# Gather stage: two groups of experts multiplied within the last query chunk, scores in two PSUM banks in turn, gather slots dealt in another order

## The chip, the core and the metric

The kernel is one program for one core of a Trainium2 chip. The metric is device time in microseconds (us), the median of several runs. Four engines compute: TensorE (PE) multiplies into eight PSUM banks, VectorE (DVE), ScalarE (ACT) and GpSimd (POOL). SyncE (SP) and POOL issue transfers, which 16 DMA engines carry.

## The reference, cut to what matters

Two transformer blocks over 512 tokens of width 1024. The change touches the last part alone, a PEER layer: for each token, eight heads each choose 16 of 16,384 experts by two lists of keys, and the chosen 128 experts (one row of `u` and one row of `v` each) are applied.

```python
q = (h @ w_q).reshape(B, S, 8, 256)
s1, s2 = q[..., :128] . keys1, q[..., 128:] . keys2
v1, i1 = top_k(s1, 16); v2, i2 = top_k(s2, 16)
vals, c = top_k(v1[..., :, None] + v2[..., None, :], 16)
expert = i1[c // 16] * 128 + i2[c % 16]
gate = softmax(vals)
act = gelu(einsum('td,ted->te', h, u_tab[expert]))
out = x + einsum('te,ted->td', gate * act, v_tab[expert])
```

## The kernel before, in words

The 512 tokens are four tiles `t` of 128 tokens, one token to a partition. Function `peer` (from L2723) is the last stage. It has two overlapping parts.

The query part multiplies `h` by `w_q` in four chunks `c` of 512 columns. Weights are loaded in halves (raw), split by ACT (L225) and DVE (L230) into a high and a low part, and multiplied in three passes (L288); one half of a chunk is 48 matmuls. After the first two tiles of chunk `c`, PE computes the scores of chunk `c-1` (`scores`, L2921) into the four banks `pa[:, 0..3]`, called work_banks in the trace, one bank for each token tile, and ACT copies them out (L3059, for the last chunk L3068). DVE finds the best keys and pairs of two heads of tile 0 per chunk (`top_head`, L2764 to L2777), and `experts` turns them into row numbers `eidx`. The scores of the last chunk, heads 6 and 7, come after all projections.

The gather part handles 4 tiles x 128 experts in groups of `GE` = 4. One gather (L2758, an indirect DMA issued by POOL) brings the joined `u` and `v` rows of one expert for each of 128 tokens, 1 MB, into one of `PRE` = 16 slots; slot numbers run with the experts, 0 to 15 and again. The slots lie in tiles that other work has to give up first: slot 7 and 8 in the raw weight tiles, 9 to 12 free when the first half of the last chunk is multiplied, 13 to 15 when all of it is. From the seventeenth gather on, POOL waits on `v_used`, which PE counts up when it is done with the slot's expert. For a group, DVE takes the dot products of the `u` rows with `h` (`scores_of`, L2974, four instructions with an accumulator read each), ACT applies Gelu (L3093), DVE multiplies by the gate (L2993), ACT makes four diagonal matrices (L3074), and PE multiplies the `v` rows by these (`weigh`, L2881, two products for each expert that the trace shows as four matmuls). `h` for this is placed into PSUM by `place_rows` (L2986): tile 0's copy goes to `pa[:, 2:4]`, and its sums to `pa[:, 0:2]`, so both must be empty of scores. In groups 1 and 3 of tile 0 DVE also does `top_head` for heads 6 and 7, and in group 5 `experts(0, 4)`.

The order on every engine is written by hand and runs in order. DVE before the gather part, at L3007: sixteen empty instructions, then `place_rows(0)`, then group 0, group 1, head 6, group 2 and so on.

## Time and profile before

| | us |
|---|---|
| median of 3 runs | 3196.71 (3194.85 to 3198.69) |
| the profiled execution | 3194.21 |
| its span | 3192.4 |
| last query product to first gather-part product | from 1905.1 to 1913.3 |
| gather part, from its first dot product | 1907.7 to the end |

All times below are microseconds from the start of the span. A row of a timeline gives start, duration, engine, line and operation, out and in, and in brackets how long the engine was idle before and what ended that. Read the gather part by its transfers first, then by who releases them.

### The profile page before, as it was taken

What the parts mean: (1) busy time and instruction counts of PE and PEld (TensorE: products, weight loads), DVE (VectorE), ACT (ScalarE), POOL (GpSimd) and SP (SyncE); (2) the same over time, 40 slices, a digit from 0 to 9 for tenths busy, and PEclk for the clock granted to TensorE, in tenths of its full rate; (3) what the DMA queues carried; (4) which work ended last, traced back from release to release, by engine and by line L of the source; (5) the groups of instructions that cost most, each with busy time, mean ns of one, the idle gap of its engine ahead of it and who ended that gap; (6) DMA issues with size and microseconds to landing.
All of it is one profiled execution on the core that took longest, in us unless ns stands there. A gap on an engine that the chain in (4) does not pass through costs nothing. (4 is left out here: it accounts for less than half of the span.)

```text
span 3192.4 us, 29218 instructions
## 1 busy us (share of the span) xinstructions
PE 2806.0 (88%) x10768; PEld 1854.4 (58%) x10768; DVE 1844.1 (58%) x3601; ACT 904.7 (28%) x1684; POOL 738.2 (23%) x724
## 2 busy tenths in 40 slices
PE   6999999999899989999999989777778778777878
PEld 5888587766677667889877873333333333333333
DVE  4772535343543556455634478777777777777554
ACT  3122223343346736432422332111111111111111
POOL 0000200000110514254000124333333333333331
PEclk7999999999999999999999999989998988899898
DMA  6494164521445574543623369999999999999997
GB/s 245 157 319 179 53 236 140 184 106 40 158 158 185 153 231 170 205 146 106 225 85 120 146 250 392 422 422 422 422 421 422 421 422 421 422 421 422 422 422 294
DMA packets 190583, 844.96 MB, mean 265 GB/s; under 512 B 17124, under 2 KB 19428, under 8 KB 123879
## 3 DMA queue, kind: packets, MB, share of 16 engines
q0 software_dynamic: 73728, 536.90, 40.5%
q1 hardware_dynamic: 116712, 306.18, 27.9%
q8 instruction: 86, 1.41, 0.2%
q14 instruction: 57, 0.47, 0.0%
HBM read 830.44 MB, written 146.80 MB: 306 GB/s over the span
## 5 line engine op out<-in xcount | busy, mean ns | idle before, releaser
L230 DVE TENSOR_TENSOR weights_low<-weights_raw,weights_high 128x2048 fp32r<-128x2048 f32 x108 | 250.5, 2320 | 424.2 <-ACT weights_high L225 414.9
L288 PE MATMUL proj_banks<-h_low,weights_high 128*128 128x512 f32 x896 | 356.1, 397 | 28.1 <-DVE weights_low L230 9.1
L225 ACT CAST weights_high<-weights_raw 128x2048 fp32r<-128x2048 f32 x108 | 206.0, 1907 | 608.4 <-PE proj_banks L288 586.1
L288 PE MATMUL proj_banks<-h_high,weights_low 128*128 128x512 f32 x896 | 350.6, 391 | 0.0
L288 PE MATMUL proj_banks<-h_high,weights_high 128*128 128x512 f32 x896 | 350.6, 391 | 0.0
L3093 ACT ACTIVATE coef<-dots 128x4 f32<-128x4 f32 x127 | 26.1, 205 | 810.0 <-DVE dots L2974 810.0
L3074 ACT ACTIVATE sig<-shape_consts,coef 128x128 f32<-128x128 f32 x512 | 163.7, 390 | 249.9 <-DVE coef L2993 249.9
L288 PEld LDWEIGHTS proj_banks<-h_low,weights_high 128*128 128x128 f32 x896 | 169.4, 189 | 66.4 <-issue 22.4
L288 PEld LDWEIGHTS proj_banks<-h_high,weights_low 128*128 128x128 f32 x896 | 169.7, 189 | 36.5 <-issue 1.9
L288 PEld LDWEIGHTS proj_banks<-h_high,weights_high 128*128 128x128 f32 x896 | 169.3, 189 | 35.8
L288 PE MATMUL proj_banks<-weights_high,h_low 128*128 128x512 f32 x448 | 177.2, 395 | 0.0
L288 PE MATMUL proj_banks<-weights_high,h_high 128*128 128x512 f32 x448 | 174.4, 389 | 0.0
L288 PE MATMUL proj_banks<-weights_low,h_high 128*128 128x512 f32 x448 | 174.3, 389 | 0.0
L2758 POOL DMA_INDIRECT rows_over_parts<-joined_rows,eidx x128 | 122.3, 956 | 218.7 <-PE work_banks L2881 106.4
L2881 PE MATMUL proj_banks<-rows_over_parts,sig 128*128 128x512 f32 x256 | 131.0, 660 | 41.8 <-ACT sig L3074 41.8
L2881 PE MATMUL work_banks<-rows_over_parts,sig 128*128 128x512 f32 x256 | 131.2, 662 | 40.1 <-ACT sig L3074 40.1
L2881 PE MATMUL proj_banks<-sig 128*128 128x512 f32 x192 | 96.1, 639 | 38.7 <-ACT sig L3074 38.7
L2881 PE MATMUL work_banks<-weights_raw,sig 128*128 128x512 f32 x128 | 80.3, 762 | 54.8 <-ACT sig L3074 54.8
L2758 POOL DMA_INDIRECT sig<-joined_rows,eidx x96 | 90.9, 946 | 153.3 <-PE proj_banks L2881 78.0
L2881 PE MATMUL proj_banks<-weights_raw,sig 128*128 128x512 f32 x128 | 77.4, 738 | 49.8 <-ACT sig L3074 49.8
L2881 PEld LDWEIGHTS proj_banks<-rows_over_parts,sig 128*128 128x128 f32 x256 | 52.6, 211 | 117.6 <-issue 63.1
L2881 PEld LDWEIGHTS work_banks<-rows_over_parts,sig 128*128 128x128 f32 x256 | 53.1, 212 | 115.6 <-issue 63.7
(515 smaller groups left out, 5843.3 us busy)
## 6 DMA issues: line engine op xcount, KB each, us to landing
joined_rows<-in_peer_u_dram SPq DMA_DIRECT2D x64, 1024.0 KB, 7.2
joined_rows<-in_peer_v_dram SPq DMA_DIRECT2D x64, 1024.0 KB, 7.2
weights_raw<-in_w_in_dram SPq DMA_DIRECT2D x36, 1024.0 KB, 5.1
weights_raw<-in_ret_w_in_dram SPq DMA_DIRECT2D x24, 1024.0 KB, 5.2
ret_gate<-in_mod_w_dram SPq DMA_DIRECT2D x20, 1024.0 KB, 12.1
weights_raw<-in_fox_w_in_dram SPq DMA_DIRECT2D x16, 1024.0 KB, 5.5
weights_raw<-in_ret_w_out_dram SPq DMA_DIRECT2D x8, 1024.0 KB, 5.2
weights_raw<-in_peer_w_q_dram SPq DMA_DIRECT2D x8, 1024.0 KB, 6.3
```

The lines of the kernel that those rows point to most:

```text
L225: nc.scalar.copy(whi[h][:, :, :], raw[h][:, :, :]).then_inc(high_ready[h], 1)
L230: nc.vector.tensor_tensor(wlo[h][:, :, :], raw[h][:, :, :], whi[h][:, :, :].bitcast(F32), ALU.subtract).then_inc(w_split[h], 1)
L288: last = nc.tensor.matmul(out_tile, lhs, rhs, start=(start and j == 0), stop=(stop and j == 2))
L2758: return nc.gpsimd.indirect_dma_start(out=to, out_offset=None, in_=joined, in_offset=bass.IndirectOffsetOnAxis(ap=eidx[:, t, k:k + 1].bitc ...
L2881: last = nc.tensor.matmul(sums(t, half), diag[:, g % SETS, e, :], v_row(g % SETS, e)[:, half * CW:(half + 1) * CW], start=(g == 0 and e == 0),
L3074: nc.scalar.activation(diag[:, n_of % SETS, e, :], ident, ACT.Copy, scale=coef[:, n_of % SETS, e:e + 1]).then_inc(diag_ready, 1)
L3093: nc.scalar.activation(coef[:, g % SETS, :], dots[:, g % SETS, :], ACT.Gelu).then_inc(gelu_done, 1)
```

## The change

Two groups (`EARLY` = 2, experts 0 to 7 of tile 0) are moved out of the gather part into the last query chunk. DVE scales `h` in SBUF (`xr`) and takes their eight dot products ahead of heads 4 and 5; ACT makes their diagonals in `hot`; PE multiplies group 0 between the two halves of the last chunk and group 1 between that chunk and its scores. For this the banks `pa[:, 0:2]` must be free of scores, so that all scores use banks 2 and 3 in turn. `place_rows(0)` then only copies. Experts 13 to 16 take slots 0 to 3, experts 17 to 19 take the late slots 13 to 15, and from expert 20 on the sixteen slots go round. The empty instructions that count up `v_used` (PE) and `dot_done` (DVE) move to the start of the stage.

```diff
+        EARLY = 2
+        ALONE = 13
+        h_scaled = sem("peer_h_scaled")
...
+            def diag_of(n_of, e):
+                return diag_early[:, n_of, e, :] if n_of < EARLY else diag[:, n_of % SETS, e, :]
...
+            def slot_of(n):
+
+                if n < ALONE:
+                    return n
+                if n < PRE + GE:
+                    return n - ALONE if n < ALONE + GE else n - GE
+                return slot_of((n - GE) % PRE + GE)
...
-                            pe.wait_ge(kt_read, 4) if c == 0 else pe.wait_ge(sc_ready, 4 * (c - 1) + t + 1)
+                            pe.wait_ge(kt_read, 4) if c == 0 and t < 2 else pe.wait_ge(sc_ready, 4 * c + t - 1)
                             for f in range(4):
                                 m = 4 * c + f
-                                last = nc.tensor.matmul(pa[:, t, f * P:(f + 1) * P], qt[:, f, t * P:(t + 1) * P],
+                                last = nc.tensor.matmul(pa[:, 2 + t % 2, f * P:(f + 1) * P], qt[:, f, t * P:(t + 1) * P],
...
+                    for e in range(PRE):
+                        nc.tensor.nop().then_inc(v_used, 1)
                     project_half(pe, 0, 0, parts)
...
+                        if c == n - 1:
+                            weigh(pe, 0, 0)
                         project_half(pe, c, 1, parts)
+                    weigh(pe, 0, 1)
                     scores(n - 1)
...
+                    for e in range(PRE):
+                        nc.vector.engine_nop().then_inc(dot_done, 1)
                     for c in range(n):
                         split_second(low, c)
                         if c == n - 1:
                             softmax(0, 0)
+                            dve.wait_ge(h_loaded[0], 16)
+                            nc.vector.tensor_scalar_mul(xr[:, :], xr[:, :], roots[:, 0:1]).then_inc(h_scaled, 1)
+                            dve.wait_ge(h_scaled, 1)
+                            for g in range(EARLY):
+                                scores_of(0, g, by=xr[:, :])
+                            for g in range(EARLY):
+                                weights_of(0, g)
...
-                            scores_of(t, g)
+                            if t or g >= EARLY:
+                                scores_of(t, g)
                             if t == 0 and g < 8:
-                                weights_of(t, g)
+                                if g >= EARLY:
+                                    weights_of(t, g)
                                 if g in (1, 3):
                                     top_head(0, 6 + g // 2)
...
+                        else:
+                            for n_of in range(EARLY):
+                                coefficients(n_of)
+                            for n_of in range(EARLY):
+                                act.wait_ge(coef_ready, n_of + 1)
+                                diagonals(n_of)
...
+                        if use_of[k] > 1:
+                            pool.wait_ge(v_used, PRE + k + 1 - (ALONE if k < PRE + GE else PRE))
+                        elif slot_of(k) in freed:
+                            pool.wait_ge(*freed[slot_of(k)])
+                        gather_pair(pair(k), k // HK, k % HK).then_inc(loaded_sem(k), 16)
```

What stands in a row on PE at the end of the query part. proj_banks rows (L288) are the projection, rows of L2921 (L2944 after) the scores, rows of L2881 (L2904 after) `weigh`. Before:

```order
L288 MATMUL proj_banks<-h_high,weights_high 128x512
L2921 MATMUL work_banks<-peer_keys_t,sig 128x128 x16
L2881 MATMUL work_banks<-u_rows_first,sig 128x512 x4
L2881 MATMUL work_banks<-sig 128x512 x6
L2881 MATMUL work_banks<-x_res,sig 128x512 x4
L2881 MATMUL work_banks<-weights_raw,sig 128x512 x4
L2881 MATMUL work_banks<-rows_over_split,sig 128x512 x4
L2881 MATMUL work_banks<-rows_over_parts,sig 128x512 x8
L2881 MATMUL work_banks<-rows_over_split,sig 128x512 x2
```

After, between the halves of the last chunk, and then at its end:

```order
L288 MATMUL proj_banks<-h_high,weights_low 128x512
L288 MATMUL proj_banks<-h_high,weights_high 128x512
L2904 MATMUL work_banks<-u_rows_first,peer_hot 128x512 x4
L2904 MATMUL work_banks<-sig,peer_hot 128x512 x4
L288 MATMUL proj_banks<-h_low,weights_high 128x512
L288 MATMUL proj_banks<-h_high,weights_low 128x512
L288 MATMUL proj_banks<-h_high,weights_high 128x512
```

```order
L288 MATMUL proj_banks<-h_high,weights_low 128x512
L288 MATMUL proj_banks<-h_high,weights_high 128x512
L2904 MATMUL work_banks<-sig,peer_hot 128x512 x2
L2904 MATMUL work_banks<-x_res,peer_hot 128x512 x4
L2904 MATMUL work_banks<-weights_raw,peer_hot 128x512 x2
L2944 MATMUL work_banks<-peer_keys_t,sig 128x128 x16
L2904 MATMUL work_banks<-weights_raw,sig 128x512 x2
L2904 MATMUL work_banks<-rows_over_split,sig 128x512 x4
```

Products of four experts now stand between the halves, and products of the next four ahead of the scores, which were the first thing after the projection.

What stands in a row on DVE around `place_rows(0)` (the write of work_banks from x_row; ISA rows are the dot products and their accumulator reads, x16 the empty instructions). Before:

```order
L2768 MAX_INDEX peer_cidx<-peer_vals,peer_cand 128x8
L3007 ISA x16
L2986 TENSOR_SCALAR work_banks<-x_row,shape_consts 128x512 x2
L2974 ISA u_rows_first,dots<-u_rows_first,work_banks 128x1024
L2974 ISA dots 128x1
L2974 ISA u_rows_first,dots<-u_rows_first,work_banks 128x1024
L2974 ISA dots 128x1
L2974 ISA sig,dots<-sig,work_banks 128x1024
L2974 ISA dots 128x1
L2974 ISA sig,dots<-sig,work_banks 128x1024
```

After:

```order
L2824 TENSOR_TENSOR egate<-egate,peer_den 128x64
L3000 TENSOR_SCALAR x_row<-x_row,shape_consts 128x1024
L2982 ISA u_rows_first,dots<-u_rows_first,x_row 128x1024
L2982 ISA dots 128x1
L2982 ISA u_rows_first,dots<-u_rows_first,x_row 128x1024
L2982 ISA dots 128x1
L2982 ISA sig,dots<-sig,x_row 128x1024
```

```order
L2774 MAX_INDEX peer_cidx<-peer_vals,peer_cand 128x8
L3032 COPY work_banks<-x_row 128x512 x2
L2770 MAX peer_v<-peer_sc 128x8
L2771 MAX_INDEX peer_i<-peer_v,peer_sc 128x8
L2772 MATCH_REPLACE peer_sc<-peer_v,peer_sc 128x128
```

```order
L2773 MAX peer_vals<-peer_cand 128x8
L2774 MAX_INDEX peer_cidx<-peer_vals,peer_cand 128x8
L2982 ISA weights_raw,dots<-weights_raw,work_banks 128x1024
L2982 ISA dots 128x1
L2982 ISA rows_over_split,dots<-rows_over_split,work_banks 128x1024
```

The dot products with x_row stand in the query part. After `place_rows(0)` comes the search of head 6 (MAX to MAX_INDEX), twelve rows of it left out here, and only then the first dot product of group 2.

The gathers on POOL, before and after, from expert 7 on (x2 is two gathers):

```order
L2758 DMA weights_raw<-joined_rows,eidx 128x2048 x2
L2758 DMA rows_over_split<-joined_rows,eidx 128x2048 x2
L2758 DMA rows_over_parts<-joined_rows,eidx 128x2048 x4
L2758 DMA rows_over_split<-joined_rows,eidx 128x2048
L2758 DMA u_rows_first<-joined_rows,eidx 128x2048 x2
L2758 DMA sig<-joined_rows,eidx 128x2048 x3
L2758 DMA x_res<-joined_rows,eidx 128x2048 x2
```

```order
L2764 DMA weights_raw<-joined_rows,eidx 128x2048 x2
L2764 DMA rows_over_split<-joined_rows,eidx 128x2048 x2
L2764 DMA rows_over_parts<-joined_rows,eidx 128x2048 x2
L2764 DMA u_rows_first<-joined_rows,eidx 128x2048 x2
L2764 DMA sig<-joined_rows,eidx 128x2048 x2
L2764 DMA rows_over_parts<-joined_rows,eidx 128x2048 x2
L2764 DMA rows_over_split<-joined_rows,eidx 128x2048
L2764 DMA sig<-joined_rows,eidx 128x2048
```

The slots in u_rows_first and sig come after thirteen gathers and no longer after sixteen; the late slots follow them.

## Rows read from the trace of the kernel before

**Rows 1.** The page: DMA rate in 40 slices of the span, and the gathers' queue.

```profile
GB/s 245 157 319 179 53 236 140 184 106 40 158 158 185 153 231 170 205 146 106 225 85 120 146 250 392 422 422 422 422 421 422 421 422 421 422 421 422 422 422 294
...
q0 software_dynamic: 73728, 536.90, 40.5%
```

**Rows 2.** Windows of 5 us: busy time of engines, TensorE clock, DMA share, GB/s.

```profile
core 0: us, PE busy (x) PEld busy (x) DVE busy (x) ACT busy (x) POOL busy (x), PEclk, DMA share, GB/s
1875.00:1880.00 5.00, 5.00 (x24) 4.14 (x23) 4.66 (x11) 3.93 (x4) 0.00 (x0) 1.00 0.02 3
...
1910.00:1915.00 5.00, 1.72 (x2) 0.84 (x3) 4.73 (x12) 1.48 (x5) 0.00 (x0) 0.50 0.40 162
1915.00:1920.00 5.00, 5.00 (x9) 2.11 (x8) 4.56 (x18) 1.48 (x5) 1.25 (x2) 0.68 0.14 23
1920.00:1925.00 5.00, 5.00 (x13) 2.26 (x12) 4.72 (x16) 0.00 (x0) 2.66 (x4) 1.00 0.96 356
1925.00:1930.00 5.00, 5.00 (x12) 2.03 (x12) 4.73 (x10) 1.14 (x5) 2.66 (x4) 1.00 0.98 375
```

**Rows 3.** Timeline of POOL: gathers of experts 16 and 24.

```profile
1917.82 0.94 POOL L2758 DMA_INDIRECT u_rows_first<-joined_rows,eidx  x1 [13.73 <-PE work_banks L2881]
...
1931.77 0.94 POOL L2758 DMA_INDIRECT weights_raw<-joined_rows,eidx  x1 [0.85 <-PE work_banks L2881]
```

**Rows 4.** Timeline of DVE: softmax's end, `place_rows`, group 0, group 1, group 2, `experts(0, 4)`.

```profile
1883.24 0.22 DVE L2818 TENSOR_TENSOR egate<-egate,peer_den 128x64 f32<-128x64 f32 x1
...
1906.27 1.41 DVE L2986 TENSOR_SCALAR work_banks<-x_row,shape_consts 128x512 f32<-128x512 f32 x2 [10.31 <-ACT peer_sc L3068]
...
1907.71 1.22 DVE L2974 CUSTOM_DVE_ANT_0 u_rows_first<-u_rows_first,work_banks 128x1024 f32<-128x1024 f32 x1
...
1912.28 0.08 DVE L2974 DVE_READ_ACCUMULATOR2_ANT dots<- 128x1 f32 x1
...
1917.63 0.16 DVE L2993 TENSOR_TENSOR coef<-coef,egate 128x4 f32<-128x4 f32 x1 [0.27 <-ACT coef L3093]
...
1923.94 1.22 DVE L2974 CUSTOM_DVE_ANT_0 weights_raw<-weights_raw,work_banks 128x1024 f32<-128x1024 f32 x1
...
1950.17 0.22 DVE L2790 TENSOR_TENSOR egate<-peer_vals 128x64 f32<-128x64 f32 x1
...
1959.57 1.22 DVE L2974 CUSTOM_DVE_ANT_0 weights_raw<-weights_raw,work_banks 128x1024 f32<-128x1024 f32 x1
```

**Rows 5.** Timeline of PE: scores of chunks 2 and 3, then `weigh`.

```profile
1880.33 3.73 PE L2921 MATMUL work_banks<-peer_keys_t,sig 128*128 128x128 f32 x32
...
1901.28 3.81 PE L2921 MATMUL work_banks<-peer_keys_t,sig 128*128 128x128 f32 x32 [0.88 <-ACT sig L3065]
...
1913.28 6.13 PE L2881 MATMUL work_banks<-u_rows_first,sig 128*128 128x512 f32 x8 [8.20 <-ACT sig L3074]
...
1965.14 3.78 PE L2881 MATMUL work_banks<-weights_raw,sig 128*128 128x512 f32 x4 [5.40 <-ACT sig L3074]
...
1972.50 7.03 PE L2881 MATMUL work_banks<-rows_over_parts,sig 128*128 128x512 f32 x16
...
1997.98 1.98 PE L2881 MATMUL work_banks<-weights_raw,sig 128*128 128x512 f32 x4 [3.00 <-ACT sig L3074]
```

**Rows 6.** The chain in order of time: first to last projection of chunk 3.

```profile
1884.06 16.35 PE proj_banks L288 x72
```

**Rows 7.** Windows of 5 us again, around a pause of PE.

```profile
1960.00:1965.00 5.00, 0.00 (x0) 0.00 (x0) 4.73 (x10) 0.52 (x3) 0.94 (x1) 0.76 1.02 428
1965.00:1970.00 5.00, 4.86 (x7) 2.11 (x8) 4.69 (x11) 1.49 (x7) 0.80 (x1) 0.56 1.01 418
```

**Rows 8.** Timeline of ACT: first copy of chunk 2's scores, last of chunk 3's.

```profile
1881.42 0.59 ACT L3059 COPY peer_sc<-work_banks 128x512 f32<-128x512 f32 x1 [2.37 <-PE work_banks L2921]
...
1905.12 0.59 ACT L3068 COPY peer_sc<-work_banks 128x512 f32<-128x512 f32 x1 [0.31 <-PE work_banks L2921]
```

**Rows 9.** Line 912: scaling 128x1024 in SBUF by one number per token.

```profile
L912 DVE TENSOR_SCALAR x_res<-x_res,n_ss x4: 746/747/753, 16.2 to 18.2; 128x1024 f32<-128x1024 f32 x4
```

More of the change, by code:

```diff
@@ L2854, in sums, with pair @@
                 return pb[:, 2 + half, :] if t % 2 else pa[:, half, :]
-            def pair(s, e):
+            def slot_of(n):
[4 more added lines that the diff above has]
+                return slot_of((n - GE) % PRE + GE)
+            used, use_of = [0] * PRE, []
+            for n_ in range(TT * HK):
+                used[slot_of(n_)] += 1
+                use_of.append(used[slot_of(n_)])
+            def pair(n):
                 flat = lambda ap: ap.rearrange("p b n -> p (b n)")
-                slot = s * GE + e
+                slot = slot_of(n)
                 if slot in (7, 8):
@@ L2944, in _ @@
                             pe.wait_ge(y_added, t - 1)
-                        for g in range(NG):
+                        for g in range(EARLY if t == 0 else 0, NG):
                             weigh(pe, t, g)
@@ L2967, in _ @@
                     dve.wait_ge(sc_ready, 4 * n)
-                    def scores_of(t, g, rows=(0, GE)):
-                        for e in range(*rows):
-                            dve.wait_ge(pair_loaded[g % SETS][e], 16 * ((t * NG + g) // SETS + 1))
-                            nc.vector.tensor_tensor_reduce(
-                                out=u_row(g % SETS, e), in0=u_row(g % SETS, e), in1=hp(t),
-                                scale=1.0, scalar=0.0, op0=ALU.mult, op1=ALU.add,
-                                accum_out=dots[:, g % SETS, e:e + 1]).then_inc(dot_done, 1)
                     def place_rows(t):
@@ L3046, in _, with diagonals, coefficients @@
                 def _(act):
+                    def diagonals(n_of, lo=0, hi=GE):
+                        for e in range(lo, hi):
+                            nc.scalar.activation(diag_of(n_of, e), ident, ACT.Copy,
+                                                 scale=coef[:, n_of % SETS, e:e + 1]).then_inc(diag_ready, 1)
+                    def coefficients(n_of):
+                        act.wait_ge(dot_done, n_of * GE + (PRE + GE))
+                        nc.scalar.activation(coef[:, n_of % SETS, :], dots[:, n_of % SETS, :], ACT.Gelu
+                                             ).then_inc(gelu_done, 1)
                     for c in range(n):
```

88 lines of the change are left out of this document (44 added, 44 removed).

## Prediction

> **What bounds the kernel now.** Start with the DMA rate in 40 slices of the page [rows 1]: it is uneven up to the 24th slice and then stands at 421 to 422 GB/s for fourteen slices. That is the gather part. The gathers' queue moved 536.90 MB in 512 gathers, 1.0486 MB each, so at 422 GB/s one gather takes 2.485 us of transfer. From there on the end of the kernel is set by how much transfer is left and by when the transfers become continuous. What PE or DVE do later costs nothing as long as slots are given back ahead of the DMA. So the question is what the change does to the idle time of the DMA just before that.
>
> The windows of 5 us show it [rows 2]: from 1910 on 162 GB/s, 23 GB/s, then 356 and 375. 162 of 422 for 5 us is 1.9 us of work and 23 is 0.3, so with the slow first packets the transfers stop at about 1912 and start again at about 1919. This pause of 7 us is all that the change can win here. It ends because gather 16 (counting experts from 0) is issued at 1917.82 [rows 3]; up to then sixteen slots are full. Gather 24 is issued at 1931.77 [rows 3], but the DMA comes to it only at about 1917.8 + 8 x 2.485 + 1.3 for the slow restart of 1920 to 1930 (356 and 375 of 422 over 10 us lose that), plus the delay from issue to first bytes: before, gather 24 waits in the queue for some 7 us.
>
> The price of the kernel is thus: when is gather 24 issued, and is the DMA idle at that time? Everything from gather 24 on is the same in both kernels, 488 gathers at 2.485 us.
>
> **The change, part by part.** All times are the trace's of before, shifted as I go.
>
> 1. Empty instructions and two banks. Sixteen empty instructions on DVE stood between ACT's last copy, which ends at 1905.12 + 0.59 = 1905.71 [rows 8], and `place_rows` at 1906.27 [rows 4]: at most 0.56, of which I take 0.5 off there. PE's sixteen now stand ahead of the stage's first product; no row shows them, the nearest are DVE's sixteen, so 0.5, between 0 and 1.0. With two banks, token tile 2 must wait for the copy of tile 0. Scores began at 1880.33 and took 3.73, 0.93 a tile, so tile 2 starts 1.86 after the first [rows 5]; the copy of tile 0 ends at 1882.01, 1.68 after it [rows 8]. The wait just fits; from PE's response I take 0.1 for each of the first three score blocks and for the last, between 0 and 0.3. Together the path to the last chunk is +0.9 (0.5 and some 0.4 for the three blocks and the weight loads behind them; bounds 0 and 1.9).
>
> 2. DVE in the last chunk. Softmax ends at 1883.46 [rows 4], now 1884.4. Scaling `h` in SBUF takes 0.75, as line 912 shows for the same shape and kind [rows 9]: 1885.1. Four dot products took from 1907.71 to 1912.36 [rows 4], 4.65; eight take 9.2: 1894.3. From the last dot product of a group to its first product on PE were 0.92 (1912.36 to 1913.28, rows 4 and 5); here Gelu of group 0 is long done, so 0.8: PE can start group 0 at 1895.1. The slots are loaded, since only slots 0 to 7 can be under way there and the DMA is idle from 1875 to 1880 [rows 2]. That DVE work hides in the 10.31 us that DVE waited ahead of `place_rows` [rows 4], and the search of heads 4 and 5 still ends well before.
>
> 3. PE between the halves. The 72 projections from 1884.06 took 16.35 [rows 6], 0.227 each; the first 24 end the first half at 1889.5, now 1890.4. PE then waits 4.7 us for group 0. A group at full clock is 16 matmuls in 6.9 (16 of them took 7.03 with the last one's tail, rows 5). But a pause of 5.40 before 1965.14 had the granted clock at 0.76 and 0.56 in the two windows around it, the lower of the two levels (1.2 of 2.4 GHz) for part of both [rows 7], and the group after it took 1965.14 to 1972.50 for 12 matmuls and 1.72 for the last four, 9.1 [rows 5]; after a pause of 3.00 the first four took 1.98 and nothing was lost [rows 5]. 4.7 is nearer to 5.40, so I take 9.0 and keep 6.9 as the other end: group 0 ends at 1904.1. The second half takes 48 x 0.227 = 10.9: 1915.0. Group 1 takes 6.9: 1921.9, and there the scores of the last chunk start, which before started at 1901.28 [rows 5].
>
> The Trainium skill, page "TensorE: Matmul & The Clock Gate", section "HAM oscillation", has a rule that speaks against putting a waiting step between products: the idle gap is followed by products at half rate, so that the gap costs more than its length. By that rule group 0 costs its 9.0 here; if it did not hold, 2.1 us would go from the sum. The trace agrees with it for the pause of 5.40 and shows no loss after 3.00.
>
> 4. The way to group 2. From the start of those scores to `place_rows` were 4.99 (1901.28 to 1906.27, rows 4 and 5), now 4.7 with the empty instructions gone and a wait for a bank added: 1926.6. `place_rows` takes 1.44 (copies in place of scalings, 1906.27 to 1907.71, rows 4): 1928.0. Here the order decides: the search of head 6 stands after group 1 and so directly behind `place_rows`, ahead of the dot products of group 2. It took from 1917.7 to 1923.94 [rows 4], 6.2: 1934.2. Then 4.65 + 0.92 for group 2: PE starts it at 1939.8. PE has paused for 14 us by then. After its pause of 8.20 it started at 1913.28 and gave the first slot back at 1917.82 [rows 3, 5], 4.5; at full clock it would be 1.9. I take 4.5: gather 24 is issued at 1944.3, 12.5 us later than before.
>
> 5. The DMA. Gathers 9 to 12 are issued from about 1890.7, when the first half ends, and last to about 1902; 13 to 16 come from about 1899 on and last to 1912.5; 17 to 19 wait for the end of the projection, 1915.3, and with 20 to 23, given back by group 1 up to 1921.9, last to about 1936 with the next 0.5 MB of `h`. Then nothing is left until 1944.3. So the one pause of 7 us becomes one of 4 and one of some 9. As a difference: before, gather 16 found an idle DMA at 1917.8 and 496 gathers were left; after, gather 24 finds one at 1944.3 and 488 are left. 1944.3 - 1917.8 - 8 x 2.485 = +6.6. If the slow restart of before (1.3) does not come again, it is +5.3. Nothing tells these apart, and I take the middle, **+6.0**.
>
> 6. Slots in another order. From expert 20 on each slot is used again after sixteen, as before: 0, and it cannot gain while the DMA is full.
>
> Against the profiled execution, 3194.21 with a span of 3192.4, this is 3200.2; the median of the runs is 2.5 higher, 3196.71, which gives **3202.7**.
>
> Bounds of the sum: lowest -0.9 (part 1), -2.1 (clock in part 3), -2.6 (clock in part 4), -0.7 (restart): -0.3. Highest +1.0, +0.6 (groups slower, as 9.6 from 1913.28), +0.7: +8.3. The two clock terms will not both vanish, since the pause of 14 us is longer than any that kept the clock; without that one the low end is +2.3.
>
> **The rivals.** A, the pauses close, as the change is built for. It would need gather 24 by about 1935, 9 us earlier than I find, for instance if head 6 were not in the way (6.2) and both clock terms went (4.7). Then the second pause is gone, and of 7 us some 3 to 7 are won: 3190 to 3194. For it speaks only that eight gathers more are moved by 1936; against it the order on DVE.
>
> B, slower by more: a third pause. After group 5 DVE does `experts(0, 4)`, 1950.17 to 1959.57, 9.4 us, before group 6 [rows 4]. Before, the queue held gathers for this. Now: group 2's dots end at 1938.8, group 3 at 1943.9, head 7 at 1950.1, groups 4 and 5 at 1960.2, `experts` 1969.6, group 6 1974.6, and PE with a low clock gives slot 40 back at about 1979.9. The DMA, from 1945.6 on, needs it at 1945.6 + 16 x 2.485 = 1985.4. The margin is 5 us; if the chain runs more than that behind, each further us is a us lost. With 3 us lost the time is 3206.
>
> C, the change does nothing to the time because what it moves is hidden. That would need both pauses together to be as long as the one before, 7 us, that is 3196.7; it lies between A and the forecast and has no mechanism of its own.
>
> **How the numbers follow.** Forecast 0.74, A 0.09, B 0.12, C 0.05. What a measurement of this kernel can tell from no change is about 0.2%, 6.4 us, and the forecast of +6.0 lies just inside it: I give 0.58 of its chance to within and 0.42 to slower. Faster by over 0.2% needs under 3190.3, half of A: 0.05. Slower: 0.42 x 0.74 + 0.12 = 0.43. Within: the rest, 0.52. The range, 3197.0 to 3209.0, takes in the forecast's bounds and most of B and leaves A out.
>
> **What would show it.** In the profile after: the DMA in windows of 5 us has two pauses, near 1912 to 1916 and 1936 to 1945, and none from 1985 to 1995 (B). PE's first L2904 product is near 1895 after a wait of 4 to 5 us with a clock below 1.00 behind it; the last scores start near 1922; `place_rows` is near 1927 and the dot products of group 2 near 1934. The forecast is wrong if gather 24 comes before 1938 or if it finds the DMA at work.

## The result, and the profile after

| | before | after | ratio, 95% interval |
|---|---|---|---|
| median, 6 runs each | 3195.78 us | 3206.70 us | 1.0036 [1.0026, 1.0046] |
| the same comparison in a later set of runs | 3193.01 us | 3202.76 us | 1.0034 [1.0021, 1.0048] |
| span of the profiled execution | 3192.4 us | 3203.7 us (second set: 3199.2) | |

The kernel became 10.9 us slower by the medians (0.36% by the ratio), and 9.8 us in the second set. The forecast was +6.0. The time lies inside the range, but beyond the 0.2% that I took as the line between "within" and "slower", and of the three I had given "within" the highest chance. A ratio compares all runs of the two kernels and is not the quotient of the two medians; in the runs further down the two differ by up to 0.07%. Single runs of one kernel lie up to 12 us apart, and only the ratio has an interval.

First the DMA, in windows of 5 us of the kernel after, the columns as in [rows 2]:

```profile
1910.00:1915.00 5.00, 5.00 (x24) 4.13 (x23) 0.00 (x0) 1.07 (x2) 0.00 (x0) 1.00 0.94 393
1915.00:1920.00 5.00, 5.00 (x17) 3.01 (x16) 0.00 (x0) 0.68 (x2) 1.92 (x3) 1.00 0.18 38
1920.00:1925.00 5.00, 5.00 (x20) 2.81 (x19) 0.00 (x0) 0.01 (x1) 3.78 (x5) 1.00 0.97 395
...
1930.00:1935.00 5.00, 0.00 (x0) 0.00 (x0) 4.62 (x21) 0.00 (x0) 0.00 (x0) 0.74 1.01 421
1935.00:1940.00 5.00, 0.00 (x0) 0.00 (x0) 4.90 (x11) 0.00 (x0) 0.00 (x0) 0.50 0.75 295
1940.00:1945.00 5.00, 2.83 (x4) 1.29 (x5) 4.73 (x10) 1.48 (x5) 0.00 (x0) 0.50 0.00 0
1945.00:1950.00 5.00, 5.00 (x12) 2.27 (x11) 4.45 (x22) 1.48 (x5) 2.09 (x3) 0.89 0.43 125
1950.00:1955.00 5.00, 5.00 (x13) 2.17 (x12) 4.83 (x12) 0.00 (x0) 2.66 (x4) 1.00 0.99 360
```

The one pause of [rows 2] has become two, as forecast: the first ends in the window from 1915, the second in that from 1945. In the second, 295 GB/s of 421 for 5 us is 3.5 us of work, so the transfers stop at about 1938.5 and start again after 1946. The slow restart (356 GB/s before) is there again: 395 after the first pause, 360 after the second.

The POOL timeline has gather 24, which ends that pause. It stood at 1931.77 [rows 3]:

```profile
1924.92 0.94 POOL L2764 DMA_INDIRECT weights_raw<-joined_rows,eidx  x1 [0.31 <-issue]
1946.22 0.94 POOL L2764 DMA_INDIRECT weights_raw<-joined_rows,eidx  x1 [20.36 <-PE work_banks L2904]
```

PE's timeline shows the products that release it, and the pauses of PE ahead of them (before: [rows 5]):

```profile
1896.63 6.20 PE L2904 MATMUL work_banks<-u_rows_first,peer_hot 128*128 128x512 f32 x8 [4.55 <-ACT peer_hot L3089]
1902.67 3.60 PE L2904 MATMUL work_banks<-sig,peer_hot 128*128 128x512 f32 x8
...
1917.03 1.88 PE L2904 MATMUL work_banks<-sig,peer_hot 128*128 128x512 f32 x4
...
1923.90 2.89 PE L2944 MATMUL work_banks<-peer_keys_t,sig 128*128 128x128 f32 x24
1927.16 1.16 PE L2944 MATMUL work_banks<-peer_keys_t,sig 128*128 128x128 f32 x8 [0.37 <-ACT peer_sc L3125]
1942.16 3.78 PE L2904 MATMUL work_banks<-weights_raw,sig 128*128 128x512 f32 x4 [13.85 <-ACT sig L3089]
```

DVE's timeline shows what stands between: `place_rows`, the search of head 6 (24 more rows left out), then the first dot product of group 2 (before: [rows 4]):

```profile
1929.02 1.29 DVE L3032 COPY work_banks<-x_row 128x512 f32<-128x512 f32 x2 [20.18 <-issue]
1930.35 0.29 DVE L2770 MAX8 peer_v<-peer_sc 128x8 f32<-128x128 f32 x1
...
1936.59 1.22 DVE L2982 CUSTOM_DVE_ANT_0 weights_raw<-weights_raw,work_banks 128x1024 f32<-128x1024 f32 x1
```

All of these follow the working of the prediction, but counted from the start of the stage they come nearly 5 us later than it has them. To see where that enters, times must be taken from the stage's own start, because the start itself lies anywhere from 1796.8 to 1804.9 in the thirteen profiled executions, with no difference in the code ahead of it. The start is where PE is released for the stage's first projection: 1800.31 before, 1797.41 after. The last two columns are the prediction's time less 1800.31, and how far off it was:

| us from the stage's start | after | forecast | off |
|---|---|---|---|
| first product of group 0 | 99.2 | 94.8 | +4.4 |
| group 0 takes | 9.6 | 9.0 | +0.6 |
| scores of chunk 3 | 126.5 | 121.6 | +4.9 |
| `place_rows` | 131.6 | 126.3 | +5.3 |
| dot products of group 2 | 139.2 | 133.9 | +5.3 |
| first product of group 2 | 144.8 | 139.5 | +5.3 |
| gather 24 | 148.8 | 144.0 | +4.8 |

So 4.4 of 4.8 us are lost before group 0. The chain in order of time at the start of the stage says where. Kernel before:

```profile
1800.31 0.22 issue
1800.53 11.15 PE proj_banks L288 x48
```

Kernel after:

```profile
1797.41 2.64 issue
1800.05 13.98 PE proj_banks L288 x48
```

The first projection starts 2.4 us later after the release, and the first 48 take 2.8 us longer: 5.25 us, where my part 1 had 0.5 for PE's sixteen empty instructions. Windows of the kernel after show where the 2.8 come from, a clock at the lower of its two levels:

```profile
1800.00:1805.00 5.00, 4.95 (x12) 3.96 (x13) 1.71 (x1) 0.00 (x0) 0.00 (x0) 0.50 1.12 359
1805.00:1810.00 5.00, 5.00 (x21) 4.08 (x20) 0.00 (x0) 0.00 (x0) 0.00 (x0) 0.89 1.04 408
```

In the kernel before, the same two windows have 1.00. PE's pause ahead of this stage is 5.47 us after and was 3.06 before:

```profile
1800.53 0.47 PE L288 MATMUL proj_banks<-h_low,weights_high 128*128 128x512 f32 x1 [3.06 <-PEq L161]
```

```profile
1800.05 0.77 PE L288 MATMUL proj_banks<-h_low,weights_high 128*128 128x512 f32 x1 [5.47 <-issue]
```

The first of these two is the kernel before, the second the kernel after. All thirteen profiles divide in this way: in the five whose kernel has these instructions elsewhere or not at all, a pause of 3.03 to 3.06 us is followed by 48 projections in 11.15 to 11.17; in the eight that have them here, a pause of 5.47 to 5.51 is followed by 13.3 to 14.03.

**The balance.** By the difference of part 5, gather 24 at 148.81 and gather 16 of before at 117.51: 148.81 - 117.51 - 19.88 = +11.4; the last dot product comes 11.0 later (1392.6 and 1381.6 from the stage's start). From there to the end the profiled execution took 13.7 us, before 10.5: PE's clock fell in its last pause, of 2.83 us. Eight of the thirteen profiles have 10.5 or 10.6 here, the second one of this kernel among them, so the change does not bring these 3.2 each time; they belong to this execution, whose last pause of PE reads

```profile
3182.29 3.78 PE L2904 MATMUL proj_banks<-weights_raw,sig 128*128 128x512 f32 x4 [2.83 <-ACT sig L3089]
```

where four products at the upper level take 1.98. And the stage started 2.9 earlier. 11.0 + 3.2 - 2.9 = 11.3, the difference of the spans. In the second set the last dot product comes 10.1 later. The medians, +10.9 and +9.8, agree with 10.1 to 11.0 from this one place.

### The profile page after: what moved, and what is told of

The parts are those of the page before. It is cut to its first block and busy times, and to the rows that moved or that the text cites. A ratio compares the mean times of both kernels' runs of the same rounds, so it can differ in the third digit from the quotient of the medians.

```text
span 3203.7 us, 29219 instructions
## 1 busy us (share of the span) xinstructions
PE 2811.5 (88%) x10768; PEld 1856.2 (58%) x10768; DVE 1844.9 (58%) x3602; ACT 903.8 (28%) x1684; POOL 737.1 (23%) x724
## 5 line engine op out<-in xcount | busy, mean ns | idle before, releaser
L288 PE MATMUL proj_banks<-h_low,weights_high 128*128 128x512 f32 x896 | 358.7, 400 | 30.5 <-DVE weights_low L230 9.1
L288 PE MATMUL proj_banks<-h_high,weights_low 128*128 128x512 f32 x896 | 352.8, 394 | 0.0
L288 PE MATMUL proj_banks<-h_high,weights_high 128*128 128x512 f32 x896 | 352.5, 393 | 0.0
L288 PEld LDWEIGHTS proj_banks<-h_low,weights_high 128*128 128x128 f32 x896 | 170.6, 190 | 69.4 <-issue 24.7
L288 PEld LDWEIGHTS proj_banks<-h_high,weights_low 128*128 128x128 f32 x896 | 170.8, 191 | 37.2 <-issue 2.2
L288 PEld LDWEIGHTS proj_banks<-h_high,weights_high 128*128 128x128 f32 x896 | 170.6, 190 | 36.3
L288 PE MATMUL proj_banks<-weights_high,h_low 128*128 128x512 f32 x448 | 177.2, 395 | 0.0
L288 PE MATMUL proj_banks<-weights_high,h_high 128*128 128x512 f32 x448 | 174.4, 389 | 0.0
L288 PE MATMUL proj_banks<-weights_low,h_high 128*128 128x512 f32 x448 | 174.3, 389 | 0.0
L2904 PE MATMUL proj_banks<-rows_over_parts,sig 128*128 128x512 f32 x256 | 130.4, 646 | 40.6 <-ACT sig L3089 40.6
L2904 PE MATMUL work_banks<-rows_over_parts,sig 128*128 128x512 f32 x248 | 127.6, 652 | 39.8 <-ACT sig L3089 39.8
L2904 PE MATMUL proj_banks<-sig 128*128 128x512 f32 x192 | 97.6, 638 | 47.6 <-ACT sig L3089 47.6
L2764 POOL DMA_INDIRECT sig<-joined_rows,eidx x97 | 90.8, 936 | 187.0 <-PE proj_banks L2904 94.8
L2904 PE MATMUL work_banks<-weights_raw,sig 128*128 128x512 f32 x124 | 77.2, 757 | 61.7 <-ACT sig L3089 61.7
L2904 PE MATMUL work_banks<-sig 128*128 128x512 f32 x184 | 95.5, 652 | 34.0 <-ACT sig L3089 34.0
L2904 PE MATMUL proj_banks<-weights_raw,sig 128*128 128x512 f32 x128 | 78.0, 742 | 52.6 <-ACT sig L3089 52.6
L2904 PEld LDWEIGHTS proj_banks<-rows_over_parts,sig 128*128 128x128 f32 x256 | 50.5, 202 | 111.5 <-issue 58.4
## 6 DMA issues: line engine op xcount, KB each, us to landing
ret_gate<-in_mod_w_dram SPq DMA_DIRECT2D x20, 1024.0 KB, 13.3
```

Source lines behind the costliest of these rows:

```text
L288: last = nc.tensor.matmul(out_tile, lhs, rhs, start=(start and j == 0), stop=(stop and j == 2))
L2764: return nc.gpsimd.indirect_dma_start(out=to, out_offset=None, in_=joined, in_offset=bass.IndirectOffsetOnAxis(ap=eidx[:, t, k:k + 1].bitc ...
L2904: last = nc.tensor.matmul(sums(t, half), diag_of(t * NG + g, e), v_row((t * NG + g) * GE + e)[:, half * CW:(half + 1) * CW], start=(g == 0 ...
```

## The experiments

What had to be told apart: is the loss beyond the forecast PE's empty instructions (my theory after the result), the two banks, or the clock in group 0; and is the second pause made by the order on DVE (head 6) as the prediction says. "From start" means from the stage's start. Each experiment was measured beside the kernel before, in three sets: 3193.76 us for the first four below, 3192.46 for the next three and the combined version, 3193.01 for the last comparisons of slots. "The last dot product" is the start of DVE's last one, which stands 1381.6 from start in the kernel before and 1392.6 in the kernel after.

**PE's empty instructions moved back to where they can hide**, ahead of the first `weigh`, all else as after.

```diff
-                    for e in range(PRE):
-                        nc.tensor.nop().then_inc(v_used, 1)
                     project_half(pe, 0, 0, parts)
...
                         if c == n - 1:
+                            for e in range(PRE):
+                                nc.tensor.nop().then_inc(v_used, 1)
                             weigh(pe, 0, 0)
```

> The changed kernel with PE's sixteen empty instructions moved from the stage's start to just ahead of the products of group 0, where PE waits 4.5 us anyway. Theory: at the stage's start they take 2.4 us and let the clock fall, which costs another 2.8 us; both go, PE's first projection starts within 0.3 us of the stage's first transfer and its 48 matmuls take 11.2 us instead of 14.0, gather 24 is issued some 5.2 us earlier counted from the stage's start, and the time is 5 us less than the changed kernel's (about +5.5 on the kernel before). Rival: the slow start is chance or comes with the two banks; then the time stays within 1 us of the changed kernel's.

Measured: 3202.72 us, 1.0021 [1.0011, 1.0032]. The chain at the start of the stage reads as in the kernel before:

```profile
1804.74 0.19 issue
1804.93 11.15 PE proj_banks L288 x48
```

Gather 24 comes 142.5 from start (after: 148.8), the last dot product 1385.6 (1392.6). The pause ahead of group 0 stays 4.55, so the sixteen instructions do hide there. In this trace the one move accounts for 5.3 us at the first product of group 0 (94.0 from start against 99.2), 6.3 at gather 24 and 7.0 at the last dot product; of the part beyond 5.3, 0.8 is a clock that came back sooner in group 0 (its first eight products took 5.40 against 6.20), and the rest is not explained. The time shows less: the median is 9.0 us over the kernel before, where the kernel after was 10.9 and 9.8 over, while the ratios (1.0021 against 1.0036 and 1.0034) differ by 4 to 5 us. The twelve runs fall into two groups, four from 3194 to 3199 and eight from 3202 to 3205, and the profiled one, 3202.78, is among the eight, so what divides them is open.

**The same move alone, in the kernel before**: PE's empty instructions ahead of the first projection.

```diff
+                    for e in range(PRE):
+                        nc.tensor.nop().then_inc(v_used, 1)
                     project_half(pe, 0, 0, parts)
...
                     scores(n - 1)
-                    for e in range(PRE):
-                        nc.tensor.nop().then_inc(v_used, 1)
```

> The kernel before with one thing of the change: PE's sixteen empty instructions at the start of the query stage. Theory: PE starts 2.4 us late, the clock falls to its lower level and the first 48 projections take 14.0 us; gather 16 comes 5.2 us later onto an idle DMA, so +5 us (0.16%). Rival (each such instruction costs what I took from DVE's, 0.03 us): +0.5 us.

Measured: 3197.36, 1.0007 [0.9999, 1.0016]. The chain and the windows of this kernel:

```profile
1799.44 2.67 issue
1802.10 13.30 PE proj_banks L288 x48
```

```profile
1800.00:1805.00 5.00, 2.90 (x7) 2.35 (x8) 2.29 (x1) 1.41 (x1) 0.00 (x0) 0.50 0.87 248
```

From start, gather 16 is 4.6 later, the last dot product 4.0. The trace shows the price at its place. The time does not settle it: the medians differ by 3.6 us, the ratio says 2.3 with an interval from -0.3 to 5.1, and the start of the stage scatters by more than that between executions.

**Two banks alone, in the kernel before.**

```diff
-  pe.wait_ge(kt_read, 4) if c == 0 else pe.wait_ge(sc_ready, 4 * (c - 1) + t + 1)
+  pe.wait_ge(kt_read, 4) if c == 0 and t < 2 else pe.wait_ge(sc_ready, 4 * c + t - 1)
...
-  pa[:, t, ...]
+  pa[:, 2 + t % 2, ...]
```

> The kernel before with one thing of the change: all scores in two banks in turn. Theory: the copy of one tile ends 0.1 to 0.2 us too late for the tile after next, so +0.1 to +0.4 us for each of four blocks, the last of which shows 0.3 us in the trace of the changed kernel: +0.5 to +1, not to be told from no change. Rival: the two banks also cause the slow start of the stage: +3 to +5.

(ACT's copies read the same banks.) Measured: 3194.24, 0.9997 [0.9988, 1.0005]; gather 24 0.25 later from start, the last dot product 0.4 sooner. The two banks cost nothing that the time shows. This rules out the second suspect of part 1.

**Heads 6 and 7 searched after groups 2 and 3** instead of 1 and 3, else as after.

```diff
-                                if g in (1, 3):
-                                    top_head(0, 6 + g // 2)
+                                if g in (2, 3):
+                                    top_head(0, 4 + g)
```

> The changed kernel with the search of head 6 moved on DVE from ahead of group 2 to behind it. Theory: gather 24 finds the DMA idle and is issued by the chain place_rows, head 6, group 2; without the 6.2 us of head 6 it is issued 6.2 us earlier, with the DMA's second pause shortened by as much: -6.2 us against the changed kernel. Rival (the loss lies in the later gather part, as in the order of the slots): no change, less than 1 us.

Measured: 3200.36, 1.0020 [1.0012, 1.0029]. Gather 24 comes 6.85 us sooner from start (142.0), which is head 6 of part 4 at its price (6.2) and a little more. But the last dot product is only 4.7 sooner, and the median is 6.6 us over the kernel before, 3 to 4 less than that of the kernel after. Windows of this kernel show why, with a third pause:

```profile
1945.00:1950.00 5.00, 5.00 (x10) 2.03 (x10) 4.76 (x15) 0.00 (x0) 1.87 (x2) 0.82 0.58 188
...
1965.00:1970.00 5.00, 4.69 (x6) 2.11 (x7) 4.73 (x11) 1.48 (x6) 0.15 (x1) 0.50 0.93 392
1970.00:1975.00 5.00, 5.00 (x12) 2.09 (x12) 4.76 (x8) 3.96 (x7) 2.67 (x3) 0.93 0.72 254
1975.00:1980.00 5.00, 5.00 (x13) 2.20 (x12) 4.83 (x7) 0.00 (x0) 3.65 (x3) 1.00 0.97 359
```

Both heads now stand in front of group 4, whose first slot comes back at 1969.85, after POOL has waited 7.4 us for it. Moved later as a whole, the searches make the next pause. The search of head 6 is the second pause's largest part, and rival B's mechanism exists, at another group than I put it.

**Group 0 multiplied after the last chunk** instead of between its halves, else as after: no wait between the halves.

```diff
                         project_half(pe, c, 0, parts)
-                        if c == n - 1:
-                            weigh(pe, 0, 0)
                         project_half(pe, c, 1, parts)
+                    weigh(pe, 0, 0)
                     weigh(pe, 0, 1)
```

> The changed kernel with PE's products of group 0 moved from between the halves of the last chunk to behind it, next to those of group 1. Theory: PE then never waits for DVE's dot products, so its pause of 4.6 us and the low clock behind it (9.6 us for the group in place of 6.9) go; the last scores and gather 24 come 7.3 us earlier, counted from the stage's start, gathers 13 to 16 come some 5 us later than in the changed kernel, onto a DMA with pauses to spare. -7 us against the changed kernel. Rival (group 0 between the halves is what brings the gathers forward and pays for itself): +2 to +5 against it.

Measured: 3197.45, 1.0014 [1.0005, 1.0023] (before: 3192.46). The last scores start 119.2 from start, 7.3 sooner than the 126.5 of after:

```profile
1922.39 2.89 PE L2944 MATMUL work_banks<-peer_keys_t,sig 128*128 128x128 f32 x24
```

The pause of 4.55 and the low clock in group 0 (some 2.7) are gone. Of this 0.5 is lost again to a longer wait for a bank (0.86 where after had 0.37), and gather 24 comes 142.6 from start, 6.25 sooner. The slots of group 0 are given back later, but nobody misses them: the last dot product is 7.3 sooner. So in the trace the place of group 0 in the middle of the chunk costs as much as the empty instructions do. In the time it is 5 to 6 us: the median is 5.0 over the kernel before, where after was 10.9 and 9.8 over.

**PE's pauses filled** with products whose results nothing reads (four ahead of group 0, fourteen behind the scores). Nothing is left out; if PE's work and not its clock set the length, the kernel could only become slower.

```diff
+ for _ in range(4):
+     nc.tensor.matmul(pa[:, 0, :], ident, kt_[:, 0:4, :]..., start=True, stop=True)
  weigh(pe, 0, 0)
...
  scores(n - 1)
+ for _ in range(14):
+     nc.tensor.matmul(pb[:, 0, :], ident, kt_[:, 0:4, :]..., start=True, stop=True)
```

> The changed kernel with products added whose result nobody reads, in PE's two pauses: 4 of 0.86 us ahead of group 0 and 14 behind the last scores, some 3.4 and 12 us of pauses of 4.6 and 13.9 us. Theory: the granted clock stays at its upper level, group 0 takes 6.9 in place of 9.6 us and the first expert of group 2 1.9 in place of 4.0 us; gather 24 comes 4.8 us earlier, -4.8 us against the changed kernel. Rival (the pauses, not the clock, set the length, and these products delay what follows): 0 to +2 us.

Measured: 3202.06, 1.0023 [1.0014, 1.0032], by the ratio some 4 us less than after (by the medians next to nothing in the second set); gather 24 3.6 us sooner from start, the last dot product 4.0. PE in this kernel:

```profile
1898.91 3.70 PE L2904 MATMUL work_banks<-u_rows_first,peer_hot 128*128 128x512 f32 x8 [1.10 <-ACT peer_hot L3093]
1902.45 3.60 PE L2904 MATMUL work_banks<-sig,peer_hot 128*128 128x512 f32 x8
...
1942.60 1.98 PE L2904 MATMUL work_banks<-weights_raw,sig 128*128 128x512 f32 x4 [1.83 <-ACT sig L3093]
```

Group 0 starts as late as before this edit (99.3 from start) and takes 7.1 instead of 9.6; the first four products of group 2 take 1.98 instead of 3.78. The two clock terms of part 3 and 4 are thereby shown in the trace: 2.5 and 1.8. The rule of the Trainium skill that the prediction weighed (page "TensorE: Matmul & The Clock Gate", section "HAM oscillation": an idle gap costs more than its length) agrees with these two places and with the start of the stage. It did not have to be guessed from two rows, either: in the gather part of the kernel before, four products follow a pause of 3.8 us or more 21 times, and every time they took over 1.98; after pauses of 2 to 3 us they took 1.98 in 9 cases of 17 and longer in 8.

**Slots in the old order**, 0 to 15 and again, else as after.

```diff
-        ALONE = 13
+        ALONE = 16
```

> The changed kernel with ALONE = 16: experts 13 to 15 take the late slots 13 to 15, experts 16 to 19 the slots 0 to 3, as the kernel before deals them. Theory: gathers 13 to 23 land before gather 24 is issued either way, so the first pause of the DMA grows and the second shrinks by as much; gather 24 at the same time, 0 us against the changed kernel. Rival (the order of the slots matters for the rest of the gather part): 1 us or more either way.

Measured: 3210.23, 1.0050 [1.0034, 1.0066]. Slower than after, where part 6 had the order of slots at nothing. Since that was not expected by either theory, it was run again beside the kernel after, on one chip:

> The changed kernel once more. Theory: everything from the stage's first transfer to gather 24 repeats within 0.3 us (148.8 us), since it is set by waits within the core; the last group's products need not repeat: in the profile of the changed kernel the clock fell in their midst and PE ended 13.7 us after the last dot product began, in the kernel before 10.5. If that is chance, 10.5 to 13.7 here too; if the change causes it, 13.7 again. Time +10 to +12 us against the kernel before.

> The changed kernel with ALONE = 16 again, now on the same chip as the changed kernel. In its first profile ACT waited 5.2 us between the last copies of scores, for something outside the engines, and gather 24 was 4.5 us later than in the changed kernel; up to there the two agreed. Theory: the wait comes with the transfers, since with the old order of slots eleven gathers are queued at that time; then it is there again, with gather 24 at 152 or later and a time 3 to 5 us over the changed kernel's. Rival: it was chance, and both kernels take the same time within 1.5 us.

Measured: after 3202.76, 1.0034 [1.0021, 1.0048]; old slots 3207.50, 1.0052 [1.0038, 1.0066]. Gather 24 comes 153.3 and 153.4 from start in the two runs of the old order, and 148.8 in both of the new. The medians of this set differ by 4.7 us; with five runs each and intervals that overlap, the time alone would not prove it, and the four traces carry the claim. The windows and ACT's timeline of the second run with old slots:

```profile
1905.00:1910.00 5.00, 5.00 (x18) 3.13 (x17) 4.65 (x20) 0.00 (x0) 0.00 (x0) 1.00 0.21 87
1910.00:1915.00 5.00, 5.00 (x24) 4.14 (x23) 0.13 (x1) 1.17 (x2) 0.00 (x0) 1.00 0.02 3
1915.00:1920.00 5.00, 5.00 (x21) 3.46 (x20) 0.00 (x0) 1.17 (x2) 0.98 (x2) 1.00 0.00 0
```

```profile
1926.23 0.59 ACT L3125 COPY peer_sc<-work_banks 128x512 f32<-128x512 f32 x1 [7.17 <-PE work_banks L2944]
1927.73 0.59 ACT L3125 COPY peer_sc<-work_banks 128x512 f32<-128x512 f32 x1 [0.91 <-PE work_banks L2944]
1932.01 0.58 ACT L3125 COPY peer_sc<-work_banks 128x512 f32<-128x512 f32 x1 [3.69 <-remote]
1934.18 0.58 ACT L3125 COPY peer_sc<-work_banks 128x512 f32<-128x512 f32 x1 [1.59 <-remote]
```

Two things follow. The slot order does what the first pause needs: with the old one gather 13 must wait for the end of the chunk and the DMA stands still from about 1906 to 1920. The price, though, does not come by that pause, because the second pause shrinks by as much (the DMA moves 396 to 428 GB/s from 1925 to 1950 here). It comes by ACT: its last two score copies wait 3.7 and 1.6 us, where the same two waits in after are 0.18 and 0.49, and that is the 4.6 us by which `place_rows` and all behind it come later. The profile calls what ended these waits remote: it shows no instruction that did. The same two copies in the kernel after:

```profile
1927.28 0.58 ACT L3125 COPY peer_sc<-work_banks 128x512 f32<-128x512 f32 x1 [0.18 <-PE work_banks L2944]
1928.35 0.58 ACT L3125 COPY peer_sc<-work_banks 128x512 f32<-128x512 f32 x1 [0.49 <-PE work_banks L2944]
```

The long waits stand in both runs of this kernel (3.65 and 1.57 in the first). Eleven gathers are issued in a row at 1918.7 to 1931.1 just there, with 0.3 us between them. Whether that has to do with it is open: the combined version with the old order (below) also issues eleven one after the other, 0.3 to 0.8 us apart and the last just before the copies, and has no such wait. That ACT waited for its own instructions is not shown either, as neither trace has a transfer of the instruction queues from 1918 to 1936. The cause stays open.

**A version that puts the findings together**: no empty instructions on PE (the waits on `v_used` count without them), group 0 after the chunk, and head 6 in pieces: its key searches ahead of `place_rows`, while PE's last scores and copies run, its pairs behind group 2, head 7 behind group 3.

```diff
-                    for e in range(PRE):
-                        nc.tensor.nop().then_inc(v_used, 1)
...
-                        if c == n - 1:
-                            weigh(pe, 0, 0)
                         project_half(pe, c, 1, parts)
+                    weigh(pe, 0, 0)
...
+                    dve.wait_ge(sc_ready, 4 * (n - 1) + 1)
+                    top_keys(0, 6, 0)
+                    top_keys(0, 6, 1)
...
-                        dve.wait_ge(v_used, PRE + (t + 1) * NG * GE)
+                        dve.wait_ge(v_used, (t + 1) * NG * GE)
...
-                                if g in (1, 3):
-                                    top_head(0, 6 + g // 2)
+                                if g == 2:
+                                    top_pairs(6)
+                                elif g == 3:
+                                    top_head(0, 7)
...
-                            pool.wait_ge(v_used, PRE + k + 1 - (ALONE if k < PRE + GE else PRE))
+                            pool.wait_ge(v_used, k + 1 - (ALONE if k < PRE + GE else PRE))
```

> The changed kernel with its three losses taken out: PE's sixteen empty instructions dropped (the waits on their semaphore count from 0), group 0 multiplied behind the chunk, and head 6 split: the search of its keys ahead of place_rows, where DVE waits 3 us for the other tiles' scores, and the search of its pairs behind group 2. Theory: counted from the stage's start the last scores start at 115, gather 24 is issued at 131, the DMA has hardly a pause from gather 9 on, and of the 7 us pause of the kernel before 5 to 6 are won: -5.5 us (0.17%) against the kernel before. Rival (a later pause opens, since groups 3 to 6 follow later on DVE): the gain is lost in part, 0 to -3 us, with DMA windows under 400 GB/s behind gather 24.

Measured: 3185.94, 0.9976 [0.9967, 0.9984]: 6.5 us faster than the kernel before by the medians, 7.7 by the ratio. DVE's timeline, then the windows:

```profile
1912.42 0.29 DVE L2770 MAX8 peer_v<-peer_sc 128x8 f32<-128x128 f32 x1 [9.45 <-ACT peer_sc L3127]
...
1917.10 1.29 DVE L3032 COPY work_banks<-x_row 128x512 f32<-128x512 f32 x2 [1.30 <-issue]
```

```profile
1900.00:1905.00 5.00, 5.00 (x13) 2.20 (x12) 2.80 (x10) 0.00 (x0) 2.17 (x4) 1.00 0.83 272
1905.00:1910.00 5.00, 5.00 (x13) 2.28 (x12) 0.00 (x0) 0.00 (x0) 3.78 (x5) 1.00 0.98 380
1910.00:1915.00 5.00, 3.54 (x26) 2.88 (x24) 2.40 (x13) 1.15 (x2) 3.44 (x4) 1.00 1.00 423
...
1920.00:1925.00 5.00, 1.00 (x1) 0.50 (x2) 4.66 (x13) 1.48 (x5) 0.00 (x0) 0.50 1.00 415
```

The key searches fit into a wait that DVE had anyway (9.45 us of it are left). Gather 24 comes 131.3 from start, as early as in the kernel before (131.5), 17.5 sooner than in after. In the kernel before the eight gathers ahead of it had only just been issued; here they have been issued by 116.6 from start, and from gather 9 on the DMA dips (272 GB/s) but never stands still. The last dot product is 7.3 us sooner than before, which is the whole pause of 7 us. One loss of clock is left: the first four products of group 2 take 3.78 after a pause of 7.76.

> The version with the three losses taken out, with ALONE = 16 as well. Theory from the DMA windows of that version: its gathers 13 to 16 wait for group 0's products behind the chunk (272 GB/s from 1900 to 1905), while the slots 13 to 15 are free as soon as the chunk is multiplied, so in the old order the DMA has one short pause less: -1 us against the combined version, if ACT's wait for the outside does not grow; +3 if it does.

With slots in the old order this version measured 3183.67, 0.9975 [0.9965, 0.9986], the same within the intervals. No remote wait stands in its trace; the version with the new order has one of 0.92, and its gather 24 is 1.3 us later from start. So the other order of slots is worth 4.7 us in the kernel after and nothing here. It goes with whether ACT's last copies have the long waits, not with the order by itself.

## Why the prediction was right or wrong

The mechanism held: two pauses of the DMA, the second made by head 6 and by PE's low clock on the way to gather 24. The sign and the rough size came out. But the difference of part 5 measured +11.4 where the sum's own bounds ended at +8.3. The time lies in the stated range only because that range left room for B, a third pause, which did not occur. That part is luck.

**What bounds the kernel** (right). The end follows gather 24 and the idle time of the DMA by the difference of part 5, within 1.5 us in every run that has no third pause: where it gave +11.4, +5.1 (PE's instructions moved back) and +5.2 (group 0 after the chunk), the last dot product moved +11.0, +4.0 and +3.7. In the combined version gather 24 finds the DMA at work, so the difference does not apply (it gives -6.1); what is won there is the pause itself, 7.3.

**Part 1, empty instructions** (the term that was mis-sized). "PE's sixteen now stand ahead of the stage's first product; no row shows them, the nearest are DVE's sixteen, so 0.5, between 0 and 1.0." They take 2.4 us, 0.15 each, where DVE's take 0.035 at most, and behind the pause, now 5.47 in place of 3.06, the lower clock costs another 2.8: 5.25 in all. The upper bound was wrong, not only the value. The clock half could have been seen: the prediction itself used that a pause of 5.40 costs the clock [rows 7] and one of 3.00 doesn't [rows 5], and PE stood in a pause of 3.06 where the instructions were put. The 0.15 for each could not be read from any row. I priced them by their own length on another engine, and never asked what pause they fall into. With 5.25 in place of 0.5, the forecast's +6.0 would have been +10.8, beside +10.9 and +9.8 measured; that it comes so near is owed in part to small misses that cancel in the table above (some -0.4 ahead of group 0, +0.5 from there to the scores, +0.4 to `place_rows`, -0.5 on the last way to gather 24).

**Part 1, two banks** (right in size). +0.25 at gather 24 in place of 0.4. Of the last wait for a bank, taken as 0.1, the kernel after has 0.37 and the version without the pause between the halves 0.86.

**Parts 2 and 3** (right). The pause between the halves was 4.55 (forecast 4.7), group 0 took 9.6 (9.0). The choice of the lower clock was right, and the experiment with filled pauses confirms its price (2.5 for 2.1).

**Part 4** (right). Head 6 stands in the way at 6.2, and the first product of group 2 comes 5.6 after its first dot product, as forecast; scores to `place_rows` took 5.1 instead of 4.7, since the wait for the bank was 0.37, and gather 24 came 4.1 after the first product instead of 4.5.

**Part 5** (right). The slow restart does come again. From the issue of the gather to the full rate the windows show some 3 us lost both times (3.2 behind gather 16 before, 3.0 behind gather 24 after), so the upper of the two values holds, 0.6 over the middle that I took.

**Part 6** (right for its question, wrong in its place). After expert 20 the order costs nothing; before that it goes with 4.6 us of waits of ACT, in the kernel after alone, which the prediction did not look at and whose cause is open.

**The rivals.** A, the pauses close: no; but the combined version shows that the mechanism was sound. In its way stood head 6 and the clock in group 0, which the prediction named, the wait of 4.55 for group 0 itself, and the empty instructions, which it missed; the other clock term, at group 2, still stands in that version and no longer matters. B, a third pause: not in this kernel, where no window of 5 us from 1955 to 2255 has less than 413 GB/s, though it appeared as soon as head 6 was moved by one group. That the time came out near the 3206 forecast for B is chance. C: no.

**The chances.** The forecast of +6.0 lay 0.4 us from the line of 6.4, and I gave 0.52 to "within" and 0.43 to "slower". That was fair for that number; the number was 4.9 short, in the second set 3.8.

## What to carry to other kernels

Price a moved instruction by the pause it falls into, not only by its own length: behind a wait of PE of 3.06 us that kept the clock, 2.4 us of empty instructions cost 5.2. Where a queue feeds the kernel's end, reckon by when the first item after the filled slots is issued, and ask what stands in a row between its release and its issue; a search that stands there can be taken apart, and its pieces put into waits that exist anyway. Here, moved later as a whole, it made the next pause.

## What the hardware showed that was not expected

- An empty instruction that raises a semaphore takes 0.15 us on PE (sixteen: 2.4) and at most 0.035 on DVE (sixteen: 0.56).
- ACT's last two score copies waited 3.7 and 1.6 us for "remote" in both executions with the old order in the kernel after. Among the others only the combined version has such a wait at these copies, one of 0.92. No run shows the cause.
- The stage's start scatters by 8 us between the thirteen profiles (1796.8 to 1804.9) with the same code ahead of it, and by 0.5 and 2.4 between the two profiles of one kernel. A comparison of two profiles has to be made from a common event.
- Among short pauses of PE the length alone does not decide on the clock: it held through 3.06 us at the stage's start and 3.00 in [rows 5], and fell in the last pause of the kernel after, 2.83 us (four products took 3.78 instead of 1.98). This is common: in the gather parts of the thirteen profiles, 170 of 379 pauses of 2 to 3 us were followed by four products that took over 1.98, and so were all 298 of 3.8 us or more.
- After these pauses the gathers do not come back to 420 GB/s at once: the two full windows of 5 us behind the restart have 356 and 375 GB/s in the kernel before, 395 and 426 after the first pause of the kernel after, 360 and 421 after its second.
